# Output projection of a transformer block as seven block products instead of eight

**Trace summary.** The page is one execution under the profiler, slowest core; times in us unless marked ns, Lnnn a source line. Parts: engine busy times, 40 slices in busy tenths (PEclk is TensorE's granted clock), DMA queues, the critical chain, the costliest instruction groups (busy, mean ns, idle before and its releaser), DMA issues.

```text
span 1249.4 us, 18361 instructions
## 1 busy us (share of the span) xinstructions
PE 1216.6 (97%) x6833; PEld 1081.5 (87%) x6833; DVE 873.8 (70%) x1030; ACT 541.6 (43%) x801; POOL 371.7 (30%) x262
## 2 busy tenths in 40 slices
PE   6999999999999999999999999999999999999997
PEld 5888888888888889987888888999999988887786
DVE  5115999999987777778373214576769796677887
ACT  6234211122246665673352225544653244446555
POOL 2454443444445554563623322000120000002101
PEclk9999999999999999999999999999999999999999
DMA  6347988899899797765335222343694343348633
GB/s 196 90 135 168 203 186 189 198 238 239 174 262 230 167 220 181 176 99 148 104 105 207 81 68 85 103 134 120 169 218 135 118 152 122 131 134 211 166 131 118
DMA packets 167954, 197.04 MB, mean 158 GB/s; under 512 B 12767, under 2 KB 125469, under 8 KB 167884
## 3 DMA queue, kind: packets, MB, share of 16 engines
q1 hardware_dynamic: 133580, 147.85, 38.1%
q0 software_dynamic: 32000, 41.95, 21.0%
q10 hardware_dynamic: 2304, 6.29, 1.3%
HBM read 186.63 MB, written 76.55 MB: 211 GB/s over the span
## 4 chain that ended last, share of the span: by engine, by line
PE 78%; issue 6%; DMA 6%; ACT 3%; POOL 3%; DVE 3%; SPq 1%; POOLq 0%; ACTq 0%; DVEq 0%
PE psum L461 34%; PE psum L2180 16%; PE psum L2159 15%; DMA raw<-in_w_mlp_in 3%; PE psum L2083 3%; PE psum L2121 3%; PE psum L1942 2%; PE psum L1972 1%; POOL wlo L448 1%; PE psum L1817 1%; DMA rawx<-in_w_mlp_out 1%; PE psum L1954 1%; DMA wsums<-in_w_mlp_out 1%; DMA raw<-in_w_mlp_out 1%; DVE olo L1387 1%
## 5 line engine op out<-in xcount | busy, mean ns | idle before, releaser
L448 POOL TENSOR_TENSOR wlo<-raw,whi 128x1024 fp32r<-128x1024 f32 (+1 forms) x80 | 181.8, 2273 | 301.4 <-ACT whi L443 298.2
L1229 DVE SCALAR_TENSOR_TENSOR psum<-cs,convw,psum 128x799 f32<-128x799 f32 x196 | 189.4, 1048 | 0.0
L461 PE MATMUL psum<-uhi,whi 128*128 128x512 f32 x592 | 152.5, 338 | 0.8 <-POOL wlo L448 0.8
L461 PE MATMUL psum<-uhi,wlo 128*128 128x512 f32 x592 | 152.9, 339 | 0.0
L461 PE MATMUL psum<-ulo,whi 128*128 128x512 f32 x592 | 152.6, 339 | 0.0
L443 ACT ACTIVATE whi<-raw 128x1024 fp32r<-128x1024 f32 (+1 forms) x80 | 79.3, 992 | 118.2 <-PE psum L461 73.4
L461 PEld LDWEIGHTS psum<-uhi,whi 128*128 128x128 f32 x592 | 91.4, 188 | 14.8 <-POOL wlo L448 1.6
L461 PEld LDWEIGHTS psum<-uhi,wlo 128*128 128x128 f32 x592 | 91.7, 188 | 12.9
L461 PEld LDWEIGHTS psum<-ulo,whi 128*128 128x128 f32 x592 | 91.5, 188 | 12.4
L2159 PE MATMUL psum<-u2hi,rawlo 128*128 128x384 f32 x304 | 101.7, 334 | 0.0
L2159 PE MATMUL psum<-u2hi,whi 128*128 128x384 f32 x296 | 99.7, 337 | 0.8 <-DVE rawlo L1555 0.8
(11 more groups left out here) (273 smaller groups left out, 3001.9 us busy)
## 6 DMA issues: line engine op xcount, KB each, us to landing
raw<-in_w_in SPq DMA_DIRECT2D x38, 512.0 KB, 4.5
isums<-in_w_mlp_in SPq DMA_DIRECT2D x32, 512.0 KB, 7.8
isums<-in_w_mlp_in POOLq DMA_DIRECT2D x32, 512.0 KB, 8.0
wsums<-in_w_mlp_out SPq DMA_DIRECT2D x32, 512.0 KB, 10.3
wsums<-in_w_mlp_out POOLq DMA_DIRECT2D x32, 512.0 KB, 10.1
raw<-wsums SPq DMA_DIRECT2D x22, 512.0 KB, 3.3
raw<-isums SPq DMA_DIRECT2D x20, 512.0 KB, 3.3
raw<-in_w_mlp_in SPq DMA_DIRECT2D x18, 512.0 KB, 3.7
```

What stands on the lines that cost most here:

```text
L448: gp.tensor_tensor(out=wlo[:, c % 2, 0:w], in0=raw[:, c % 4, 0:w], in1=whi[:, c % 2, 0:w].bitcast(F32), op=ALU.subtract).then_inc(lo_ready, 1)
L461: mm = nc.tensor.matmul(out[:, o0:o0 + n], a, b[:, k, c0:c0 + n], start=first and step == 0, stop=last and step == 2)
L1229: ins = nc.vector.scalar_tensor_tensor(out=out, in0=src, scalar=w, in1=a, op0=ALU.mult, op1=ALU.add)
```

**Starting point.**

| what | before |
|---|---|
| median of 3 runs | 1252.47 us |
| the profiled execution, its own time | 1250.95 us |
| its span in the profile | 1249.4 us |
| TensorE matmuls (PE) busy | 1216.6 us, 97% |
| VectorE (DVE) busy | 873.8 us, 70% |
| ScalarE (ACT) busy | 541.6 us, 43% |
| GpSimd (POOL) busy | 371.7 us, 30% |
| granted TensorE clock, mean | 0.997 of full speed |

**Reference program.**

```python
attn = attention(q, k, v) @ w_o_attn                 # 1024 x 1024
conv = silu(layernorm(depthwise_conv(...))) @ w_conv_out   # 1024 x 1024
h = h + (g_a * attn + g_c * conv) @ w_out            # 768 x 1024 times 1024 x 1024
u = rms(h, norm_mlp)
h = h + square(relu(u @ w_mlp_in)) @ w_mlp_out       # hidden size 4096
return rms(h, norm_final)
```

**Modification.** The output projection too is made as seven products of blocks: tokens in halves of 384, the 1024 summed features in halves of 512, output columns in halves of 512. A product takes two units of 18 matmuls, 14 units in all. Sums of blocks of `w_out` for four products are made in DRAM during the projections ahead; the fifth product's is made in SBUF by negating one block and adding the other by DMA. Differences of blocks of `zacc` are made on VectorE, and each product has its own high and low parts. Every product is added to or subtracted from one or two quarters of `h1`, three tiles each. The first transposes stand in the last unit, ahead of its last nine matmuls; the other twelve blocks' stand in units 2 to 4 of the next stage instead of 1 to 3. The high part of a unit's weights is made before the differences of the left operand, and on VectorE these stand behind the additions of a product.

```diff
-U_IN = U_OUT + KD
+OUT_STEPS = 2
+OUT_UNITS = 7 * OUT_STEPS
+U_IN = U_OUT + OUT_UNITS
...
+OUT_MIX = (
+    dict(a=((0, 0),), b=((0, 1), (1, 1)), to=((0, 1, 1), (1, 1, 1))),
+    dict(a=((0, 0), (0, 1)), b=((1, 1),), to=((0, 0, 1), (0, 1, -1))),
+    dict(a=((1, 1),), b=((0, 0), (1, 0)), to=((0, 0, 1), (1, 0, 1))),
+    dict(a=((0, 1), (1, 1)), b=((1, 0), (1, 1)), to=((0, 0, 1),)),
+    dict(a=((0, 0), (1, 1)), b=((1, 1), (0, 0)), to=((0, 0, 1), (1, 1, 1)), negate=True),
+    dict(a=((1, 0), (0, 0)), b=((0, 0), (0, 1)), to=((1, 1, 1),)),
+    dict(a=((1, 0), (1, 1)), b=((0, 0),), to=((1, 0, 1), (1, 1, -1))),
+)
+OUT_SUMS = (((0, 1), (1, 1)), ((0, 0), (0, 1)), ((0, 0), (1, 0)), ((1, 0), (1, 1)))
+OUT_NEGATED = 4
+def out_slot(u):
+    if u // OUT_STEPS == OUT_NEGATED:
+        return 4 + u % OUT_STEPS
+    return (u if u < OUT_STEPS * OUT_NEGATED else u - OUT_STEPS) % 4
+def out_ahead(u):
+    return [v for v in range(u) if out_slot(v) == out_slot(u)]
 MIXES = len(MIX)
 FF_UNITS = MIXES * STEPS
 THIRD = 384
 TT = THIRD // P
 FF_BANKS = ((0, 1, 2), (4, 5, 6))
 RING = 6
+TURN_UNITS = (2, 3, 4)
+OUT_BANKS = ((4, 5, 6), (0, 1, 2))
...
-        zhi = at("zhi", [P, KD, TQ], F32R, Z0 + 36096)
-        zlo = at("zlo", [P, KD, TQ], F32R, Z0 + 60672)
+        zhi = [at(f"zhi{e}", [P, KD // 2, THIRD], F32R, Z0 + 36096 + 12288 * e) for e in range(4)]
+        zlo = [at(f"zlo{e}", [P, KD // 2, THIRD], F32R, Z0 + 42240 + 12288 * e) for e in range(4)]
+        zsum = [at(f"zsum{e}", [P, KD // 2, THIRD], F32, Z0 + 42240 + 12288 * e) for e in range(4)]
...
+        osums = nc.dram_tensor("osums", [len(OUT_SUMS), OUT_STEPS, P, 2, HALF], F32, kind="Internal").ap()
...
+        wo = t["w_out"][0].rearrange("(a u k p) n -> p a u k n", a=2, u=OUT_STEPS, k=2, p=P)
+        def out_block(u, which):
+            mix, jj = OUT_MIX[u // OUT_STEPS], u % OUT_STEPS
+            if mix["b"] in OUT_SUMS:
+                return osums[OUT_SUMS.index(mix["b"]), jj]
+            a, half = mix["b"][which]
+            return wo[:, a, jj, :, half * HALF:(half + 1) * HALF]
+        def out_place(u):
+            return mraw[out_slot(u)].rearrange("p (k n) -> p k n", k=2)
+        def out_count(u):
+            return 16 * (len(out_ahead(u)) + 1 + (U_OUT // 4 if out_slot(u) < 4 else 0))
+        def out_sum_part(c, jj, which):
+            a, half = OUT_SUMS[c][which]
+            return wo[:, a, jj, :, half * HALF:(half + 1) * HALF]
+        def z_block(p, which, part):
+            half, a = OUT_MIX[p]["a"][which]
+            return zacc[:, 4 * a + 2 * part:4 * a + 2 * part + 2, half * THIRD:(half + 1) * THIRD]
+        def z_source(p, part):
+            return zsum[p % 4][:, 2 * part:2 * part + 2, :] if len(OUT_MIX[p]["a"]) > 1 else z_block(p, 0, part)
...
-            return n if n < 4 else 4 + n % 4
+            return (3, 7, 0, 1)[n] if n < 4 else 4 + n % 4
...
+            def out_sum_copy(c, jj):
+                wait(sp, copy_landed[c], (2 * STEPS + jj) * 16)
+                sp.dma_start(osums[c, jj], out_sum_part(c, jj, 0)).then_inc(copy_landed[c], 16)
...
+            def out_load(u):
+                if out_ahead(u):
+                    sp.wait_ge(unit_used, U_OUT + out_ahead(u)[-1] + 1)
+                elif out_slot(u) < 4:
+                    sp.wait_ge(lo_ready, U_OUT + u - 3)
+                else:
+                    sp.wait_ge(unit_used, U_OUT - 1 + u % OUT_STEPS)
+                if OUT_MIX[u // OUT_STEPS]["b"] in OUT_SUMS and u % OUT_STEPS == 0:
+                    sp.wait_ge(sums_landed[OUT_SUMS.index(OUT_MIX[u // OUT_STEPS]["b"])], 16 * (2 * STEPS + OUT_STEPS))
+                sp.dma_start(out_place(u), out_block(u, 0)).then_inc(m_landed[out_slot(u)], 16)
...
-                    row_units(wo, U_OUT, 0)(0, [g - 2 * KD])
+                    out_load(g - 2 * KD)
...
-            row_units(wo, U_OUT, 0)(0, [3])
-            row_units(wo, U_OUT + 4, 1)(0)
+                if g < 4 * OUT_STEPS:
+                    out_sum_copy(g // OUT_STEPS, g % OUT_STEPS)
+            for u in (3, 8, 9, 4, 5, 6, 7, *range(10, OUT_UNITS)):
+                out_load(u)
...
+            def z_high(p, part):
+                act.wait_ge(merged, KD + max(4 * a + 2 * part + 2 for _, a in OUT_MIX[p]["a"]))
+                if len(OUT_MIX[p]["a"]) > 1:
+                    act.wait_ge(z_sum, 2 * sum(len(x["a"]) > 1 for x in OUT_MIX[:p]) + part + 1)
+                if p > 3:
+                    act.wait_ge(unit_used, U_OUT + OUT_STEPS * (p - 3))
+                nc.scalar.activation(zhi[p % 4][:, 2 * part:2 * part + 2, :], z_source(p, part), ACT.Copy).then_inc(z_hi, 1)
+            def out_negate(u):
+                act.wait_ge(m_landed[out_slot(u)], out_count(u))
+                nc.scalar.activation(mraw[out_slot(u)], mraw[out_slot(u)], ACT.Copy, scale=-1.0).then_inc(wneg_ready, 1)
+            def out_hi(u):
+                if u // OUT_STEPS == OUT_NEGATED:
+                    act.wait_ge(wsum_landed[u % OUT_STEPS], 16)
+                else:
+                    act.wait_ge(m_landed[out_slot(u)], out_count(u))
+                act.wait_ge(unit_used, U_OUT + (u - 2 if u > 2 else min(u - 1, 0)))
+                nc.scalar.activation(mhi[(u + 1) % 3], mraw[out_slot(u)], ACT.Copy).then_inc(hi_ready, 1)
             for m in range(KD):
                 if m > 0:
                     hi_unit(act, U_CO, m // 4, m % 4 + 1)
-                act.wait_ge(merged, KD + m + 1)
-                nc.scalar.activation(zhi[:, m], zacc[:, m], ACT.Copy).then_inc(z_hi, 1)
+                if m == 1:
+                    z_high(0, 0)
+                if m == 3:
+                    z_high(0, 1)
+                if m == 5:
+                    z_high(1, 0)
+            out_hi(1), out_hi(2)
             nc.scalar.activation(sumsq[:, 7:8], eps[:, 0:1], ACT.Sqrt)
             def h_square(half, i):
-                n = NT * half + i
-                act.wait_ge(h_ready, n + 1)
...
-            x_hi(0)
+            out_hi(3)
+            for p, part in ((1, 1), (2, 0), (2, 1)):
+                z_high(p, part)
+            for u in range(4, OUT_UNITS):
+                out_hi(u)
+                if u == 5:
+                    out_negate(8), out_negate(9)
+                if u in (4, 6, 8, 10):
+                    z_high(u // 2 + 1, 0), z_high(u // 2 + 1, 1)
+                if u == 10:
+                    for i in range(TT):
+                        h_square(1, i)
             for i in range(TT):
-                h_square(1, i), h_rms(i)
+                h_square(0, i), h_rms(i)
+            x_hi(0), x_hi(1)
             for part in range(2):
                 u2_evict(2 * part), u2_evict(2 * part + 1), u2_hi(0, part)
-            x_hi(1)
+            for i in range(TT, NT):
+                h_square(0, i)
             for i in range(TT, NT):
                 h_square(1, i), h_rms(i)
...
+            def z_mix(p, part):
+                dve.wait_ge(merged, KD + max(4 * a + 2 * part + 2 for _, a in OUT_MIX[p]["a"]))
+                if p > 3:
+                    dve.wait_ge(unit_used, U_OUT + OUT_STEPS * (p - 3))
+                nc.vector.tensor_tensor(out=z_source(p, part), in0=z_block(p, 0, part), in1=z_block(p, 1, part),
+                                        op=ALU.subtract).then_inc(z_sum, 1)
+            def z_low(p, part):
+                dve.wait_ge(z_hi, 2 * p + part + 1)
+                nc.vector.tensor_tensor(out=zlo[p % 4][:, 2 * part:2 * part + 2, :], in0=z_source(p, part),
+                                        in1=zhi[p % 4][:, 2 * part:2 * part + 2, :].bitcast(F32), op=ALU.subtract).then_inc(z_lo, 1)
...
-                dve.wait_ge(z_hi, m + 1)
-                nc.vector.tensor_tensor(out=zlo[:, m], in0=zacc[:, m], in1=zhi[:, m].bitcast(F32), op=ALU.subtract).then_inc(z_lo, 1)
-            def tile_made(s, units, half, i):
-                if i < NT - 1:
-                    dve.wait_ge(s, (NT - 1) * half + i + 1)
-                else:
-                    dve.wait_ge(unit_used, units)
-            def h_add(half, i):
-                if half == 0:
...
+            def h_add(p, n):
+                half, side, sign = OUT_MIX[p]["to"][n // TT]
+                i = half * TT + n % TT
+                hx = h1[:, i, side * HALF:(side + 1) * HALF]
+                wait(dve, h_ready, h_posted(p) + n)
+                nc.vector.tensor_tensor(out=hx, in0=hx, in1=bank[:, OUT_BANKS[p % 2][n % TT]],
+                                        op=ALU.add if sign > 0 else ALU.subtract).then_inc(h_ready, 1)
...
-            dve.wait_ge(z_lo, KD)
-            h_add(1, 0), h_add(1, 1), h_scale(0), h_add(1, 2), h_scale(1), h_scale(2)
-            h_add(1, 3), u2_lo(0, 0), h_add(1, 4), u2_lo(0, 1), h_add(1, 5)
+            z_low(1, 1), z_low(2, 0), z_low(2, 1), z_mix(3, 0), z_mix(3, 1)
+            for e in range(2):
+                dve.wait_ge(h_landed[e], 16)
+            for p in range(MIXES - 1):
+                if p == 5:
```

(214 more changed lines are left out.)

31 lines of the change are left out of this document (5 added, 26 removed).

**After the run.** New time over old: 1.0037, so close to no change.

The kernel after took 1255.75 us, the median of 9 runs (1254.34 to 1262.60), the kernel before on the same chips 1252.31 us. The ratio is 1.0037, with a 95% interval of 1.0020 to 1.0055: slower by about 4.6 us (2.5 to 6.9), where 5.2 us less were forecast. (The two medians alone differ by 3.4 us.)

A forecast was written before the change was run, and what follows sets the result against it. TensorE was taken to bound the kernel, its matmuls forming an unbroken chain of waits. The terms -8.2 + 0.7 + 2.3 gave -5.2 us, so 1247.3 us, within 1245.0 to 1250.2.

The forecast's parts named there:

- 36 matmuls of 0.227 us less, 8.2 us: Output projection on TensorE: 288 matmuls drop to 252, 36 times 0.227 us, saving 8.2 us, all on the path.
- The helpers keep up: Output projection: VectorE needs 7.9 us for the costliest product of 8.2 us, GpSimd 2.4 us per weight unit within 4.1.
- The price of a pass: VectorE in the output projection: a pass of 768 columns takes about 0.95 us, estimated from the scaling's 0.98 us.
- The end of the stage: End of output projection: about 0.7 us idle TensorE at the first transposes, 2 to 2.5 us more behind the last tiles.
- The squares, roots and scalings of the last tiles: Behind the output projection, on the last tiles: after about 6 us of VectorE, they end near 11 or 12 us.
- The way to the other side: Output projection: slow additions or late high parts make VectorE need some 10 us a product; about 1259 us; slower: chance 0.06.

**Why the prediction was wrong.**

It put 5.2 us less (1247.3 us) against a measured ratio of 1.0037, about 4.6 us more. In its steps, a pass is one instruction of VectorE from SBUF to SBUF over 768 columns (a difference of blocks of `zacc`, or a low part of one), an addition is one that adds a finished tile from PSUM to `h1`, and GpSimd's subtraction makes the low part of a weight unit. The stage is the output projection, from its first matmul to the first of the next product. The steps:

**36 matmuls of 0.227 us less, 8.2 us: right.** With GpSimd's subtractions left out the stage took 58.7 us against 66.7 before, 8.0 less.

**The helpers keep up: wrong, and this is the step that failed.** It added up VectorE's work as if GpSimd did not exist: additions of 0.69 us and passes of 0.95 us, 7.9 us for a product of 8.2 us. The main cause of the measured outcome is that VectorE's passes from SBUF to SBUF and GpSimd's subtractions exclude each other. The change puts some twenty such passes and thirteen such subtractions into the stage, where before VectorE had little but additions from PSUM (it was busy 14 us of the stage before and 64 us after). The passes took 1.4 to 3.2 us on average, by group, instead of 0.95, the additions 0.69 us as ever. So the additions of a product were done only after TensorE wanted the PSUM banks back: TensorE idled 3.7 and 2.1 us for them in the middle of the stage and 0.7 us near its end, and 0.35 us at its start for a subtraction of GpSimd that took 3.01 us instead of 2.40. Behind the two long ones some 2.9 us more went to matmuls at the lower of the clock's two levels (0.50 granted, 1.2 GHz). The stage took 69.1 us. With GpSimd's subtractions taken away and VectorE's work untouched it took 58.7 us, and the kernel 1246.26 us (ratio 0.9953): 10.4 us of the stage were this exclusion and what followed from it. With the subtractions moved to VectorE, 16 us more for that engine, the stage took 64.4 us and the kernel as long as before (ratio 1.0000), still less than with both engines at work.

The Trainium skill, page "SBUF — State Buffer", section "Who interferes with whom", states that a VectorE instruction with two SBUF inputs contends with a GpSimd instruction that reads SBUF, and that one with at most one SBUF input, outside the 2-port modes, does not. The traces agree: 3.04 to 3.16 us for most passes with two SBUF inputs that met a subtraction of GpSimd, 0.69 us for additions with one SBUF and one PSUM input, whatever GpSimd did. The scalings of `h1`, with one SBUF input and 0.75 us alone, were stretched as well, to 2.3 and 2.7 us; no run here shows in which mode they ran. The same page, section "SBUF: two separate sides", calls it a lock held for the whole instruction. With GpSimd's subtractions in halves of 512 columns, four passes in a row agree with that, at 2.0 us each, a wait for one half and the pass itself; one pass of that run took 5.03 us, and the stage, at 68.6 us, was hardly shorter.

**The price of a pass: right alone, but read from a mixture.** The 0.95 us was taken from a mean of 0.98 us for the scaling in the kernel before. That group was five scalings of 0.75 us and one of 2.11 us, which ran beside a subtraction of GpSimd at 774 us. The line of this group with minimum, median and maximum shows it, and was a sign of the mechanism before anything was built. The kernel before also held a pass of the very kind that was to be priced, the low part of `zacc`, at 0.96 us in all eight:

```profile
L1500 DVE TENSOR_SCALAR h1n<-h,rstd x6: 752/753/2111, 763.1 to 777.2; 128x1024 f32<-128x1024 f32 x6
L1473 DVE TENSOR_TENSOR zlo<-zacc,zhi x8: 957/959/959, 649.9 to 709.3; 128x768 fp32r<-128x768 f32 x8
```

**The end of the stage, 0.7 us for fewer matmuls over the first transposes and 2.3 us for the last tiles given back: right in kind, too large.** The next stage began 0.2 us late, and its third unit had its transposes 9.95 us after the first unit's start instead of 2 x 4.19 = 8.4 us, 1.6 us. It was the same with GpSimd's subtractions left out (9.94 us), so this part is the change's own. The squares, roots and scalings of the last tiles, put at 11 or 12 us behind the projection, were done 8.7 us behind it.

**The way to the other side: the right place with the wrong reason.** The prediction's strongest case against itself was a VectorE at 10 us a product, through slower additions or late high parts, and 1259 us. VectorE did come to that in the first half of the stage, where the additions of one product followed those of the one before by 11.7, 9.9 and 10.0 us, but by the passes, not by the additions.

The sum as the runs have it, against before: stage +2.4, what follows it +1.6, the DMA work for the sums +0.4 (with this work alone put into the kernel before, the ratio was 0.9996, so it may be nothing), together +4.4 us, where 4.6 (2.5 to 6.9) were measured. Without GpSimd's subtractions: -8.0 + 1.6 + 0.4 = -6.0 us, where a ratio of 0.9953 says -5.9 (-7.9 to -3.9). The terms come from single traces, so that the sums agree better than they had to.

Open: no run shows apart which share of the 10.4 us is the lower clock; the 2.9 us are an estimate from the time between matmuls (0.43 against 0.227 us). One pass, from 730.48 us, took 4.89 us, longer than one GpSimd subtraction explains. It began while GpSimd issued two DMAs (729.68 to 732.12 us), 0.75 us ahead of the recorded start of the subtraction (731.23 us), and ended 0.83 us after that subtraction. At the same place with the subtractions in halves a pass took 5.03 us. The DMA issue alone does not do this: without subtractions on GpSimd the passes beside the same issue took 0.95 us. The rest stays open.

**What to carry to other kernels.**

Before work is put on VectorE, ask what GpSimd does at the same time. Here passes with both inputs in SBUF had to be added to the time of GpSimd's subtractions and could not be laid beside it, and cutting the subtractions in halves did not change that. Look at minimum and maximum of a group before its mean is used as a price. A block product that trades matmuls for additions pays only as far as the engines that add have room: here 8 us of matmuls were saved, and the subtractions cost them again on either engine, at 2.4 us each on GpSimd (which held the passes up) or 1.2 us each on VectorE.

**What the runs showed of the hardware.**

The exclusion goes both ways, in turn: two GpSimd subtractions beside two VectorE passes took 6.19 us instead of 4.8, while the passes took 6.23 instead of 1.82. Even a GpSimd subtraction of two columns, 0.20 us alone, took 0.81 and 0.85 us beside passes of 0.95 us.

An idle stretch of TensorE can cost more than its length. After 3.55 us of idle the granted clock was 0.50 for 2.8 us. After 1.9 us it was 1.00 for 1.5 us more and then 0.50 for 3.4 us. With the subtractions on VectorE, where the two longest idles were 1.5 us, it stayed at 1.00.
